# Expert weights in 2 MB transfers through nine slots instead of 1 MB transfers through sixteen

### Which function is being tuned?

```python
def hier_moe(h, w_group, b_group, w_router, b_router, w_gate, w_up, w_down):
    ...
    combine = jnp.sum(jax.nn.one_hot(expert_id, N_EXPERTS, dtype=F32) * weights[..., None], axis=1)
    ...
        hid = jax.nn.silu(jnp.einsum("td,edf->tef", tb, w_gate)) * jnp.einsum("td,edf->tef", tb, w_up)
        return jnp.einsum("tef,efd->td", hid * cb[..., None].astype(hid.dtype), w_down)
```

### Which lines change?

Each transfer now carries half a matrix, 2 MiB, with 16 KiB that lie together in memory for each partition, into one of nine slots of 16 KiB per partition (18 MiB in all, where 16 slots of 1 MiB were 16 MiB). The rows of the down matrix are dealt out four to a partition (row 4p+k instead of 128k+p), so the turning of the gate and up result reads every fourth column. TensorE waits for a gate and an up half ahead of quarters 0 and 2 only, and raises `weights_used` after quarters 1 and 3 and after each half of down. The final norm's gain has its own place and is loaded once, ahead of the experts' refills. The queue order of the first fills changes with the slots. Other counts (the path for overfull experts, ScalarE's and VectorE's waits) follow.

```diff
-PIECE = 2048
-EARLY_SLOTS = [8192, 10240, 20480, 22528, EXTRA]
-MERGED_SLOTS = [0, 2048, 4096, 6144, 18432]
-UNIT_SLOTS = [UNIT_RING + UNIT * i for i in range(3)]
-STAGE_SLOTS = [ROUNDED + R_STAGE + STAGE * i for i in (4, 0, 2)]
-PART_SLOTS = [H2 + 4096, H2 + 6144]
+EARLY_SLOTS = [8192, 20480, EXTRA]
+MERGED_SLOTS = [0, 4096]
+UNIT_SLOTS = [UNIT_RING, UNIT_RING + SLOT]
+PART_SLOTS = [H2 + SLOT, ROUNDED + R_STAGE]
 XE = YA
-TURNED_SLOTS = [XE + 2048]
-SLOT_AT = EARLY_SLOTS + MERGED_SLOTS + UNIT_SLOTS + STAGE_SLOTS + PART_SLOTS + TURNED_SLOTS
+G_LAST = XE + 2048
...
 PIECES = []
 for _x in range(-1, NE):
     if _x >= 0:
-        PIECES += [(kind, _x, q) for q in range(1, QS) for kind in ("gate", "up")]
+        PIECES += [("gate", _x, 1), ("up", _x, 1)]
     if _x < NE - 1:
-        PIECES += [(kind, _x + 1, 0) for kind in ("gate", "up")]
+        PIECES += [("gate", _x + 1, 0), ("up", _x + 1, 0)]
     if _x >= 0:
-        PIECES += [("down", _x, k) for k in range(4)]
-
-
-def used_by(kind, X, q):
+        PIECES += [("down", _x, 0), ("down", _x, 1)]
+
+
+def used_by(kind, X, half):
 
     if kind == "down":
-        return 8 * X + 6 + q - (X == NE - 1)
-    return 1 if X == 0 and q == 0 else 8 * X + 1 + q if q else 8 * (X - 1) + 5
+        return 4 * X + 4 + half - (X == NE - 1)
+    return 4 * X + 1 + half
...
-        g_last = at(SLOT_AT[len(PIECES) % NSLOT], D)
+        g_last = at(G_LAST, D)
...
-        ed = w_exp_down[0].rearrange("e (k p) d -> e k p d", p=P)
-
-        ed2 = w_exp_down[0].rearrange("e (u k p) d -> e u p k d", u=2, p=P)
-
-        def piece_source(kind, X, q):
+        ed = w_exp_down[0].rearrange("e (p k) d -> e p k d", k=4)
+
+        def piece_source(kind, X, half):
             if kind == "down":
-                return ed[X, q]
-            return (eg if kind == "gate" else eu)[X, q // 2, :, 4 * (q % 2):4 * (q % 2) + 4, :]
...
-        def piece(kind, X, q):
-            return at(SLOT_AT[slot_of(kind, X, q)], *((D,) if kind == "down" else (4, FE)))
+        def piece(kind, X, half):
+            return at(SLOT_AT[slot_of(kind, X, half)], *((2, D) if kind == "down" else (8, FE)))
...
-            for n in range(UNITS - 3, UNITS):
-                sp.wait_ge(split_l, 4 * (n + 1))
-                load_piece(i + n % 3)
-            i += 3
-            for k, stage in enumerate((5, 1, 3)):
-
-                last = max(m for m in range(CHUNKS) if m % STAGES in (stage - 1, stage))
-                sp.wait_ge(chunk_used, last + 1)
-                load_piece(i + k)
-            i += 3
+            sp.wait_ge(split_l, CHUNKS - 4)
+            load_piece(i)
+            sp.wait_ge(split_l, CHUNKS)
+            load_piece(i + 1)
             sp.wait_ge(chunk_used, CHUNKS)
-            for k in range(2):
-                load_piece(i + k)
-            i += 2
+            load_piece(i + 2)
+            load_piece(i + 3)
+            assert i + 4 == NSLOT
             sp.wait_ge(route_pe, 8)
-            load_piece(i)
-            assert i + 1 == NSLOT
+            sp.dma_start(g_last, g_final.partition_broadcast(P)).then_inc(final_in, 16)
             for i in range(NSLOT, len(PIECES)):
                 sp.wait_ge(weights_used, used_by(*PIECES[i - NSLOT]))
                 load_piece(i)
-            sp.wait_ge(weights_used, used_by(*PIECES[len(PIECES) - NSLOT]))
-            sp.dma_start(g_last, g_final.partition_broadcast(P)).then_inc(final_in, 16)
...
                 for kind in ("gate", "up"):
-                    pe.wait_ge(full[slot_of(kind, X, q)], landed(kind, X, q))
+                    if q % 2 == 0:
+                        pe.wait_ge(full[slot_of(kind, X, q // 2)], landed(kind, X, q // 2))
                 for c in range(4):
                     for g, kind in enumerate(("gate", "up")):
                         last = mm(bank(2)[64 * g:64 * g + 64, :], xe[:, 4 * q + c, SLOTS * e:SLOTS * e + SLOTS],
-                                  piece(kind, X, q)[:, c, :], start=(q == 0 and c == 0), stop=(q == QS - 1 and c == 3))
-                last.then_inc(weights_used, 1)
+                                  piece(kind, X, q // 2)[:, 4 * (q % 2) + c, :],
+                                  start=(q == 0 and c == 0), stop=(q == QS - 1 and c == 3))
+                if q % 2:
+                    last.then_inc(weights_used, 1)
...
-                    last = turn(bank(4)[:, f * P:(f + 1) * P], gu_part[:, f * P:(f + 1) * P], ident)
+                    last = turn(bank(4)[:, f * P:(f + 1) * P], gu_part.rearrange("p (q k) -> p k q", k=4)[:, f, :], ident)
...
-                for k in range(4):
-                    pe.wait_ge(full[slot_of("down", X, k)], landed("down", X, k))
-                    down_part(piece("down", X, k), k).then_inc(weights_used, 1)
+                for half in range(2):
+                    pe.wait_ge(full[slot_of("down", X, half)], landed("down", X, half))
+                    for k in range(2):
+                        last = down_part(piece("down", X, half)[:, k, :], 2 * half + k)
+                    last.then_inc(weights_used, 1)
```

More of the change, by code:

```diff
@@ L198 @@
 L_HIGH, L_LOW, L_WS, L_PICK, L_WORDS = 0, 1024, 2048, 2560, 3072
-LATE_ROUNDED = ROUNDED + R_STAGE + 6 * STAGE
+LATE_ROUNDED = ROUNDED + R_STAGE + 4 * STAGE
 H2 = ROUNDED
-EXTRA = 55000
-WORDS = EXTRA + 2048
+EXTRA = ROUNDED + R_WORDS
+WORDS = EXTRA + SLOT
 assert LATE_ROUNDED + L_WORDS <= EXTRA
@@ L205 @@
 SCRATCH = 1024
-PIECE = 2048
-EARLY_SLOTS = [8192, 10240, 20480, 22528, EXTRA]
-MERGED_SLOTS = [0, 2048, 4096, 6144, 18432]
-UNIT_SLOTS = [UNIT_RING + UNIT * i for i in range(3)]
-STAGE_SLOTS = [ROUNDED + R_STAGE + STAGE * i for i in (4, 0, 2)]
-PART_SLOTS = [H2 + 4096, H2 + 6144]
+EARLY_SLOTS = [8192, 20480, EXTRA]
+MERGED_SLOTS = [0, 4096]
+UNIT_SLOTS = [UNIT_RING, UNIT_RING + SLOT]
+PART_SLOTS = [H2 + SLOT, ROUNDED + R_STAGE]
 XE = YA
-TURNED_SLOTS = [XE + 2048]
-SLOT_AT = EARLY_SLOTS + MERGED_SLOTS + UNIT_SLOTS + STAGE_SLOTS + PART_SLOTS + TURNED_SLOTS
+G_LAST = XE + 2048
+SLOT_AT = EARLY_SLOTS + MERGED_SLOTS + UNIT_SLOTS + PART_SLOTS
 NSLOT = len(SLOT_AT)
@@ L221, with slot_of, landed @@
     if _x >= 0:
-        PIECES += [(kind, _x, q) for q in range(1, QS) for kind in ("gate", "up")]
+        PIECES += [("gate", _x, 1), ("up", _x, 1)]
     if _x < NE - 1:
-        PIECES += [(kind, _x + 1, 0) for kind in ("gate", "up")]
+        PIECES += [("gate", _x + 1, 0), ("up", _x + 1, 0)]
     if _x >= 0:
-        PIECES += [("down", _x, k) for k in range(4)]
-def used_by(kind, X, q):
+        PIECES += [("down", _x, 0), ("down", _x, 1)]
+def used_by(kind, X, half):
     if kind == "down":
-        return 8 * X + 6 + q - (X == NE - 1)
-    return 1 if X == 0 and q == 0 else 8 * X + 1 + q if q else 8 * (X - 1) + 5
+        return 4 * X + 4 + half - (X == NE - 1)
+    return 4 * X + 1 + half
 def gu_done(X):
[L237 to L245, removed]
+    return used_by("gate", X, 1)
+def slot_of(kind, X, half):
+    return PIECES.index((kind, X, half)) % NSLOT
+def landed(kind, X, half):
+    return 16 * (PIECES.index((kind, X, half)) // NSLOT + 1)
 C_IDENT, C_BEFORE, C_ONES, C_IOTA = 0, 128, 256, 384
@@ L506, in encoder @@
         eu = w_exp_up[0].rearrange("e (u p c) f -> e u p c f", u=2, c=8)
-        ed = w_exp_down[0].rearrange("e (k p) d -> e k p d", p=P)
-        ed2 = w_exp_down[0].rearrange("e (u k p) d -> e u p k d", u=2, p=P)
-        def piece_source(kind, X, q):
+        ed = w_exp_down[0].rearrange("e (p k) d -> e p k d", k=4)
+        def piece_source(kind, X, half):
             if kind == "down":
-                return ed[X, q]
-            return (eg if kind == "gate" else eu)[X, q // 2, :, 4 * (q % 2):4 * (q % 2) + 4, :]
+                return ed[X, :, 2 * half:2 * half + 2, :]
+            return (eg if kind == "gate" else eu)[X, half]
         def again_from(s):
             return len(range(s, len(PIECES), NSLOT))
-        def piece(kind, X, q):
-            return at(SLOT_AT[slot_of(kind, X, q)], *((D,) if kind == "down" else (4, FE)))
+        def piece(kind, X, half):
+            return at(SLOT_AT[slot_of(kind, X, half)], *((2, D) if kind == "down" else (8, FE)))
         def past(eng, s, n):
@@ L552, in again_source @@
             def again_source(e, s):
-                return (eg, eu)[s // 2][e, s % 2] if s < 4 else ed2[e, s - 4]
+                return (eg, eu)[s // 2][e, s % 2] if s < 4 else ed[e, :, 2 * s - 8:2 * s - 6, :]
             sp.dma_start(at(CONST, C_TRI), const_tables[:, 0:C_TRI]).then_inc(table_in, 16)
@@ L605, in _ @@
             with sp.If(sp_over > 0):
-                sp.wait_ge(final_in, 16)
                 with sp.Fori(1, ROUNDS) as r:
@@ L609, in _ @@
                         n = r * NE + e
-                        sp.wait_ge(weights_used, 8 * n)
+                        sp.wait_ge(weights_used, 4 * n)
                         for s in range(6):
                             sp.dma_start(again_target(s), again_source(e, s)).then_inc(full[s], 16)
-                sp.wait_ge(added, 8 * ROUNDS * NE)
```

(10 more changed lines are left out.)

### Where does the old version spend its time?

One profiled execution on the slowest core, in us unless ns is written; L12 is line 12 of the kernel. 1 busy time (PEld: TensorE's weight loads), 2 busy tenths in 40 slices (PEclk: granted clock), 3 DMA queues, 4 the chain that ended last, 5 costly groups with the idle time before them and its releaser, 6 DMA issues.

```text
span 1904.8 us, 31016 instructions
## 1 busy us (share of the span) xinstructions
PE 1812.4 (95%) x13305; PEld 1217.6 (64%) x13305; DVE 904.1 (47%) x1495; ACT 535.3 (28%) x876; POOL 77.7 (4%) x52
## 2 busy tenths in 40 slices
PE   7999999999999999999799999999999999999995
PEld 7978998987898999988643444433444434444331
DVE  6865567655546776675423333323323332323234
ACT  5653343533345665454400000000000000000001
POOL 0011020120200000110000000000000000000000
PEclk9999999999999999999899999999999999999997
DMA  6543333433233447757589999999999999999994
GB/s 237 189 143 112 112 112 112 134 112 132 96 129 119 147 146 254 253 204 265 211 352 421 420 421 420 422 422 421 421 421 420 421 421 421 420 421 420 421 421 190
DMA packets 128005, 539.94 MB, mean 283 GB/s; under 512 B 15601, under 2 KB 15867, under 8 KB 78075
## 3 DMA queue, kind: packets, MB, share of 16 engines
q1 hardware_dynamic: 127595, 537.92, 71.9%
q10 hardware_dynamic: 272, 0.01, 0.0%
HBM read 535.80 MB, written 2.10 MB: 282 GB/s over the span
## 4 chain that ended last, share of the span: by engine, by line
PE 44%; DMA 4%; DVE 2%; issue 0%; SPq 0%; ACT 0%; DVEq 0%; ACTq 0%
PE banks L1001 22%; PE banks L1025 10%; PE banks L987 6%; DMA arena<-in_w_exp_up_dram 4%; PE banks L1040 4%; DVE arena L1816 1%; PE banks L1010 1%; PE banks L973 0%; DVE arena L1873 0%; SPq L547 0%; DVE arena L1865 0%; DVE late L1807 0%; PE banks L958 0%; DVE arena L1707 0%; DVE late L1788 0%
## 5 line engine op out<-in xcount | busy, mean ns | idle before, releaser
L659 PE MATMUL banks<-rounded 128*128 128x256 f32 (+1 forms) x1664 | 513.6, 309 | 8.2 <-DVE rounded L1427 4.6
L660 PE MATMUL banks<-rounded 128*128 128x256 f32 (+1 forms) x1664 | 500.7, 301 | 0.0
L661 PE MATMUL banks<-rounded 128*128 128x256 f32 (+1 forms) x1664 | 500.2, 301 | 0.0
L1427 DVE TENSOR_TENSOR rounded<-arena,rounded 128x512 fp32r<-128x512 f32 x480 | 335.6, 720 | 218.6 <-ACT rounded L1141 216.0
L1141 ACT ACTIVATE rounded<-arena 128x512 fp32r<-128x512 f32 x480 | 296.6, 630 | 396.1 <-PE banks L661 394.0
L1001 PE MATMUL banks<-arena 128*64 128x512 f32 x1400 | 367.3, 597 | 4.5 <-DMA arena<-in_w_exp_up_dram 3.4
L659 PEld LDWEIGHTS banks<-rounded 128*128 128x128 f32 x1664 | 320.0, 192 | 30.0 <-issue 10.0
L661 PEld LDWEIGHTS banks<-rounded 128*128 128x128 f32 x1664 | 320.2, 192 | 10.5
L660 PEld LDWEIGHTS banks<-rounded 128*128 128x128 f32 x1664 | 320.3, 192 | 9.2
L1816 DVE SCALAR_TENSOR_TENSOR arena<-banks,arena 128x512 f32<-128x512 f32 x256 | 192.1, 750 | 225.8 <-PE banks L1040 211.8
L1001 PEld LDWEIGHTS banks<-arena 128*64 128x64 f32 x1400 | 108.9, 137 | 184.2 <-issue 182.6
(11 more groups left out here) (258 smaller groups left out, 1153.0 us busy)
## 6 DMA issues: line engine op xcount, KB each, us to landing
arena<-in_w_exp_down_dram SPq DMA_DIRECT2D x89, 1024.0 KB, 26.4
arena<-in_w_in_dram SPq DMA_DIRECT2D x88, 1024.0 KB, 4.9
arena<-in_w_exp_up_dram SPq DMA_DIRECT2D x88, 1024.0 KB, 24.9
arena<-in_w_exp_gate_dram SPq DMA_DIRECT2D x87, 1024.0 KB, 26.0
upper<-in_w_exp_gate_dram SPq DMA_DIRECT2D x41, 1024.0 KB, 26.1
upper<-in_w_exp_up_dram SPq DMA_DIRECT2D x40, 1024.0 KB, 26.1
upper<-in_w_exp_down_dram SPq DMA_DIRECT2D x39, 1024.0 KB, 26.4
arena<-in_w_out_dram SPq DMA_DIRECT2D x16, 1024.0 KB, 5.3
```

The source lines that it names most:

```text
L659: mm(out, lh, rh, start=first, stop=False, skip_group_check=True)
L660: mm(out, lh, rl, start=False, stop=False, skip_group_check=True)
L661: return mm(out, ll, rh, start=False, stop=final, skip_group_check=True)
L1427: tt_(low, unit(m // 4)[:, m % 4, :], high.bitcast(F32), ALU.subtract).then_inc(split_l, 1)
```

### How long did it take before?

| what | value |
|---|---|
| median of 3 runs | 1908.4 us |
| the profiled execution | 1906.66 us, span 1904.8 us |
| granted TensorE clock, mean | 0.985 of full speed |
| PE busy | 1812.4 us (95% of the span) |
| DVE busy | 904.1 us (47%) |
| ACT busy | 535.3 us (28%) |
| read from and written to memory by DMA | 539.94 MB, mean 283 GB/s |
| gate, up and down pieces, issue to landing, median | 24.9 to 26.4 us each |

### What happened to the run time?

New time over old: 1.0401, so slower.

The changed kernel takes 1984.84 us (median of 4 runs, 1981.06 to 1987.59) where the kernel before takes 1906.37 us beside it: a ratio of 1.0401, 95% interval 1.0384 to 1.0417, or 78.5 us slower. The profiled execution has a span of 1985.8 us.

A forecast was written before the change was run, and what follows sets the result against it. The prediction took DMA and TensorE as nearly equal limits in the expert phase, with TensorE binding once the queue gains about 1%. Its sum was 1908.4 - 6.5 + 1 to 2 of friction, about 1904 us, range 1896 to 1914.

The forecast's parts named there:

- the matmuls do not change: Expert phase: TensorE's matmuls stay as they were and only the DMA queue's rate changes; no size given.
- a coarse grain with 1917 us: Expert phase and tail: DMA keeps pacing, 4.4 us lost at the tail and as much in waits; slower by over 0.5%: 0.14.
- The rate of longer rows: Expert weight queue: 16 KB rows gain at most 4% over 421 GB/s, with half of that or less expected.
- the 24 ns of the forecast: Weight queue: estimated cost per row, if the gap between 339 and 421 GB/s is such a cost.
- The 6.5 us that the faster queue was to return: Expert phase: TensorE's seven waits for expert weights, 4.0 + 2.5 us, the most a faster queue can return.
- a gain of about 1% in the rate makes TensorE the limit: Expert phase: queue gain beyond about 1% is lost, since TensorE's own work then limits.
- the one or two us that fewer waits on TensorE were to give: Expert phase: fewer waits on TensorE may give one or two us.
- The start, said to cancel: First fills: one more 2 MB stored ahead, 5 us, cancels a first refill coming 3.65 us and more later.
- The tail, 4.4 us if the DMA still paces: End: third quarter and scatter must wait for the last gate and up halves, 4.4 us lost; none with a faster queue.

The follow-up runs named there:

- the count put right: Changed kernel with used_by for a down half lowered to 4X+3+half, so both ScalarE's copy and the down-slot refills are released one count earlier: 1911.47 us, ratio 1.0029.

### Why was the prediction wrong?

**The main cause.** The change slowed the kernel because ScalarE's copy of each expert's down result waits for one count too many. It is released by the next expert's second quarter of gate and up instead of by the down matmuls, and the first scatter of TensorE then waits 2.02 us, for 31 of the 32 experts where the kernel before did not: 31 x 2.02 = 62.6 us. With that one wait lowered by a count the changed kernel took 1911.8 us instead of 1984.8 us; with that one wait raised in the kernel before, it took 1978.8 us instead of 1907.3 us. Releasing the refills of the down slots a count earlier, and leaving the copy late, gave 1982.6 us, which is no gain beyond the spread of the runs.

**The step that failed** is the forecast's sentence that the matmuls do not change and that what changes is the rate of the queue. It took the new formulas of counts as a renaming and costed only bytes, rates and grain; that one engine might wait longer for another stood in its sum at nothing, and without a reason. What the matmuls wait for is not the same. Setting each count that TensorE raises (4X+1 to 4X+4) against each count that is waited for (4X+5 for the copy) would have shown it, and the trace of before had its price: a copy and a subtraction of two tiles each, 1.92 us from the start of the one to the end of the other (1419.04 to 1420.96), hidden under a quarter of 3.65 us. The forecast of 1904 us, with 1914 us as the upper end, rests on this omission; the way to a slower kernel that it named, a coarse grain with 1917 us, was another mechanism.

**The rest of the 78.5 us.** From the first gather to the start of the last scatter matmul the kernel before takes 1890.3 - 946.2 = 944.1 us and the changed one 1971.4 - 951.9 = 1019.5 us, 75.4 us more. Two experts took 57.80 us before (from one ScalarE copy of the gate and up result to the next but one); now they take 62.07 us, 2 x 2.02 of it the new waits, and in some pairs 63.76 or about 65.37 us. The longer pairs are those with a lower granted clock: 1.00 in a pair of 62.07 us, 0.97 in one of 63.76 and 0.95 in one of 65.38, with the same 302 matmuls. Three pairs of the changed kernel, then a piece of the second one:

```profile
1164.07:1226.14 62.07, 57.05 (x302) 24.40 (x304) 18.45 (x28) 4.73 (x9) 0.00 (x0) 1.00 0.96 405
1288.21:1351.97 63.76, 58.74 (x302) 24.77 (x304) 18.45 (x28) 4.73 (x9) 0.00 (x0) 0.97 0.94 395
1601.93:1667.31 65.38, 60.36 (x302) 25.21 (x304) 18.46 (x28) 4.73 (x10) 0.00 (x0) 0.95 0.94 396
```

```profile
1300.00:1305.00 5.00, 5.00 (x26) 1.69 (x24) 0.00 (x0) 0.00 (x0) 0.00 (x0) 1.00 1.03 439
1305.00:1310.00 5.00, 2.98 (x14) 0.88 (x12) 2.67 (x4) 1.09 (x2) 0.00 (x0) 0.90 1.01 413
1310.00:1315.00 5.00, 5.00 (x21) 1.83 (x18) 0.66 (x2) 0.00 (x0) 0.00 (x0) 0.76 0.98 410
1315.00:1320.00 5.00, 5.00 (x39) 3.74 (x39) 0.95 (x2) 0.00 (x0) 0.00 (x0) 1.00 1.02 436
```

TensorE stood still for about 2 us between 1305 and 1310, and the granted clock fell from then to 1315, to a mean of 0.76 in the third of the short stretches. Over 14 pairs there are five of 63.76 us and two of about 65.37, 5 x 1.7 + 2 x 3.3 = 15.1 us above 62.07. The pair ahead of these 14, also at a clock of 0.97, adds another 1.7, an estimate from the size of the others. So 62.6 us of waits, 16.8 us of slower clock and 0.23 us by which each of the 15 pairs is longer beside that (62.07 - 57.80 - 4.04) make 82.9 us. From this go about 7.4 us that waits for weights had cost the kernel before: its last three pairs were longer than 57.80 by 0.2, 2.0 and 3.1 us, and its last expert waited 0.92 + 0.65 + 0.65 us. That gives 75.5 us, where 75.4 were measured. Some 5.7 us more lie ahead of the experts in this one profiled execution, whose first gather starts at 951.9 us and not at 946.2. They are no effect of the expert loop: with only the refills put right the first gather starts at 946.8 us.

**The rate of longer rows: the direction was right, the size within what was said.** The forecast expected half of 4% or less. With the count put right the full queue moves 427 GB/s in rows of 16 KB where 8 KB rows moved 421, 1.4% more. If that gain is a cost per row, it is about 9 ns by these two rates and 16 engines (an estimate), not the 24 ns of the forecast. The Trainium skill, page "DMA: Bandwidth & Descriptors", section "Where 436 GB/s comes from", puts the ceiling of the ports into the on-chip memory at 435.2 GB/s; both measured rates lie under it (single stretches of 5 us in the fence above read 436 and 439 GB/s, at a share above 1). The same section of the Trainium skill lets the memory's side bind at about 358 GB/s for such transfers; the one core at work here moved 421 and 427 GB/s, so for this case the measurement decides.

**The 6.5 us that the faster queue was to return: wrong.** With the count put right TensorE still waited for weights, 9.1 us in 8 waits, against 6.5 us in 7 waits before. The forecast held that a gain of about 1% in the rate makes TensorE the limit. But TensorE with its own short waits needs 57.8 us for two experts, and their 25.17 MB need 25.17 / 421 = 59.8 us before and 25.17 / 427 = 58.9 us after: the gap was 3.4%, and a rate higher by 1.4% closes less than half of it. The kernel before hid it with weights fetched ahead: its pairs took 57.8 us until about 1660, and 58.0, 59.8 and 60.9 us after that. The kernel with the count put right took 57.9 us only until about 1438 us and then 59.2 us on the mean of seven pairs. Of the one or two us that fewer waits on TensorE were to give, nothing shows in the undisturbed pairs: 57.89 us against 57.80. The matmuls are not quite the same either, as the turning of the gate and up result reads every fourth column: one weight load of it takes 211 ns instead of 140 and one matmul 284 ns instead of 273 (medians). A stretch of TensorE at 98% busy does not say that it is the limit nor how near the other one is; the time of a whole round does.

**The start, said to cancel: it costs.** One more 2 MB ahead is worth 5 us. Against it the first refill of the kernel with the count put right is issued 17.4 us after the first gather (969.2 - 951.8), where the kernel before issued it 10.0 us after (956.2 - 946.2), since a slot now comes free only after two quarters. Its stretches at the start:

```profile
950.00:960.00 10.00, 8.36 (x43) 6.96 (x45) 3.63 (x13) 0.26 (x2) 0.00 (x0) 0.64 0.01 2
960.00:970.00 10.00, 10.00 (x64) 5.64 (x62) 3.63 (x15) 0.00 (x0) 0.00 (x0) 1.00 0.00 0
970.00:980.00 10.00, 9.24 (x48) 3.44 (x45) 1.09 (x3) 2.75 (x4) 0.00 (x0) 1.00 0.99 390
980.00:990.00 10.00, 10.00 (x50) 3.33 (x48) 0.90 (x2) 1.08 (x2) 0.00 (x0) 1.00 1.00 424
990.00:1000.00 10.00, 10.00 (x63) 5.36 (x60) 3.40 (x5) 0.00 (x0) 0.00 (x0) 1.00 0.79 315
```

The DMA engines stand still from 950 to 970 us and pause once more after 990. The kernel before moved 95 GB/s and 317 GB/s in the two stretches of 10 us that start at 950 and 960, and 418 GB/s or more in each of the five that follow. This gap and the coarser grain run the stock down sooner; no run separates the two. What they cost together can be read at the last wait for weights: it ends 1865.70 - 946.2 = 919.5 us after the first gather before, and 1870.69 - 951.8 = 918.9 us after it with the count put right. Up to there the faster rate and the extra 2 MB gave back just 0.6 us more than the gap and the grain took.

**The tail, 4.4 us if the DMA still paces: it came, and the sum had left it out.** The DMA did pace to the end. The last wait for weights and the last scatter of both kernels, first before, then with the count put right:

```profile
1865.70 0.61 PE L1001 MATMUL banks<-upper,arena 128*64 128x512 f32 x1 [0.65 <-DMA arena<-in_w_exp_up_dram]
1889.74 1.22 PE L1040 MATMUL banks<-late 64*128 64x512 f32 x4 [1.70 <-DVE arena L1816]
```

```profile
1870.69 0.61 PE L986 MATMUL banks<-upper,arena 128*64 128x512 f32 x1 [0.76 <-DMA arena<-in_w_exp_up_dram]
1898.99 1.22 PE L1029 MATMUL banks<-late 64*128 64x512 f32 x4 [1.70 <-DVE arena L1805]
```

Before, only the last quarter of gate and up stands behind the last wait; now the third quarter and a scatter stand there as well. From that wait to the last scatter it is 24.04 us before and 28.30 us with the count put right, 4.3 us more. The stop itself is no longer than before (0.76 us against 0.65), so a list of waits does not show this loss. It is of the size of the whole difference that is left: 1911.5 us against 1907.3.

**Inside the range, but not by its sum.** With the count put right the kernel takes 1911.5 us, which lies in the forecast's 1896 to 1914 us. That is luck in part: the 6.5 us did not come back, and the tail that the sum left out came.

### What carries over to other kernels?

When a change alters how often a semaphore is raised, write down the sequence of its values and set every wait on it against it, those of engines that the change is not about too. Here a wait that came one event late cost 73 us and changed nothing else, so only the time and the trace told of it. When transfers get coarser, look also at how much work stands behind the last one. And where two limits lie within a few per cent, compare the times of a whole round (here two experts: 57.8 us of TensorE against 59.8 us of DMA) rather than busy shares, and ask how much fetched-ahead work hides the difference.

### What did the runs show of the hardware that was not expected?

Stops of 2.02 us, once in about 30 us, went with drops of TensorE's granted clock: 0.97 to 0.99 in each 200 us from 1100 to 1700 us, both in the changed kernel and in the kernel before with the late copy, where the kernel before, whose stops from 1000 to 1700 us were 12 of 1.0 us each, had 1.00. The slowest gate and up matmul of the changed kernel between 1400 and 1500 us took 1061 ns beside a median of 592 ns, 1.8 times as long, where the two levels of the clock are 2.4 and 1.2 GHz. The Trainium skill, page "TensorE: Matmul & The Clock Gate", section "HAM oscillation — how this bites in real kernels", tells of a kernel whose waits of about 3 to 5 us between bursts of matmuls throw the clock back to its slow level each time. This trace agrees that repeated stops and the slow level go together, at 15.1 us over 14 pairs of experts, but its stops are shorter, and only nine losses of about 1.7 us fall on the 28 stops of these pairs. That the stops cause the drops was not tested by itself. The clock was back at 1.00 in both kernels in which the copy was on time; in the one with both waits lowered it stayed there through two stops of 2.13 us, 178 us apart (1634 and 1812 us).

A weight load of the turning takes 211 ns where it reads every fourth column of a float32 tile and 140 ns where it reads them in order; the matmul behind it takes 284 ns instead of 273.

Doubling the rows from 8 to 16 KB raised a queue that was already full by 1.4%, from 421 to 427 GB/s, and by no more in any stretch of 100 or 200 us.
